# First tiles, first weights and the last tile's end in another order: an encoder block with attention and a gated convolution on eight cores

**Profiler page.** The page is one execution under the profiler, slowest core; times in us unless marked ns, Lnnn a source line. Parts: engine busy times, 40 slices in busy tenths (PEclk is TensorE's granted clock), DMA queues, the critical chain, the costliest instruction groups (busy, mean ns, idle before and its releaser), DMA issues.

```text
span 1550.0 us, 34955 instructions; the slowest of 8 cores (1539.2 to 1550.0 us)
## 1 busy us (share of the span) xinstructions
PE 1497.8 (97%) x13457; PEld 960.2 (62%) x13696; DVE 547.9 (35%) x1179; ACT 806.5 (52%) x1167; POOL 122.3 (8%) x188
## 2 busy tenths in 40 slices
PE   5899999999999999999999999999999999999997
PEld 3445444666676776777767777677776776444443
DVE  4576435413322243223322242123421333233333
ACT  4553453455666566666666666656666567111111
POOL 1111122000000000000000100000000011000000
PEclk9999999999999999999999999999999999999999
DMA  9778988012011211201201421120120138344332
GB/s 213 211 197 191 257 205 203 20 22 47 10 22 24 54 22 22 49 10 41 48 9 22 78 54 22 22 49 11 41 49 9 22 61 163 132 156 163 149 150 109
DMA packets 30437, 129.39 MB, mean 83 GB/s; under 512 B 3762, under 2 KB 6210, under 8 KB 21570
## 3 DMA queue, kind: packets, MB, share of 16 engines
q0 software_dynamic: 12096, 44.05, 17.0%
q1 hardware_dynamic: 18180, 83.09, 15.6%
HBM read 154.39 MB, written 16.78 MB: 110 GB/s over the span
## 4 chain that ended last, share of the span: by engine, by line
PE 92%; DMA 3%; DVE 2%; issue 2%; ACT 0%; POOL 0%; DVEq 0%; SPq 0%; POOLq 0%; ACTq 0%
PE PS L559 27%; PE PS L592 15%; PE PS L534 15%; PE PS L744 14%; PE PS L579 14%; PE PS L505 5%; DMA MIX<-wkv 2%; DMA MIX<-x_own 2%; DVE MIX L952 1%; PE PS L471 1%; PE PS L528 0%; PE PS L521 0%; PE PS L566 0%; DVE MIX L968 0%; ACT PG L889 0%
## 5 line engine op out<-in xcount | busy, mean ns | idle before, releaser
L889 ACT ACTIVATE PG<-PS,SMALL 128x1024 bf16<-128x1024 f32 x512 | 570.1, 1114 | 374.7 <-PE PS L579 374.1
L559 PE MATMUL PS<-HN,WR 128*128 128x512 bf16 x1751 | 438.9, 379 | 2.5
L592 PE MATMUL PS<-V,PG 128*128 128x129 bf16 x4096 | 316.7, 220 | 1.9 <-ACT PG L889 1.8
L592 PEld LDWEIGHTS PS<-V,PG 128*128 128x128 bf16 x4096 | 267.1, 98 | 80.2 <-issue 3.8
L559 PEld LDWEIGHTS PS<-HN,WR 128*128 128x128 bf16 x1792 | 171.4, 98 | 191.9
L534 PEld LDWEIGHTS PS<-WQA,HN 128*128 128x128 bf16 x4096 | 245.9, 98 | 44.6
L534 PE MATMUL PS<-WQA,HN 128*128 128x128 bf16 x4096 | 264.6, 219 | 0.0
L744 PE MATMUL PS<-HN,MIX 128*128 128x512 bf16 x754 | 175.0, 379 | 0.7
L579 PE MATMUL PS<-OGQ,KT 128*128 128x512 bf16 x435 | 135.7, 379 | 4.0
L579 PE MATMUL PS<-QT,KT 128*128 128x512 bf16 x433 | 135.1, 379 | 4.2
L744 PEld LDWEIGHTS PS<-HN,MIX 128*128 128x128 bf16 x768 | 75.1, 98 | 90.6
(11 more groups left out here) (136 smaller groups left out, 1189.5 us busy)
## 6 DMA issues: line engine op xcount, KB each, us to landing
WR<-wcv POOLq DMA_DIRECT2D x28, 512.0 KB, 5.2
MIX<-x_oth SPq DMA_DIRECT2D x11, 1024.0 KB, 10.4
MIX<-x_own SPq DMA_DIRECT2D x10, 1024.0 KB, 8.7
WQA<-x_own SPq DMA_DIRECT2D x10, 1024.0 KB, 6.8
TAB<-tabq SPq DMA_DIRECT2D x32, 256.0 KB, 3.1
PG<-x_own SPq DMA_DIRECT2D x6, 1024.0 KB, 4.8
HN<-wout POOLq DMA_DIRECT2D x12, 512.0 KB, 11.7
WR<-x_own SPq DMA_DIRECT2D x6, 1024.0 KB, 4.8
```

Source lines behind the costliest of these rows:

```text
L559: ins = pe.matmul(out=PS[:, conv_bank(n), :], lhsT=WC[w_home(wi)][:, kc, :], rhs=HN[:, b, kc, :], start=(kc == 0), stop=(kc == KC - 1))
L592: ins = pe.matmul(out=PS[:, 4 + qt // 2, (qt % 2) * 256:(qt % 2) * 256 + 129], lhsT=PT[e % 3][:, i, qt * 128:(qt + 1) * 128], rhs=V1[:, h ...
L889: act.activation(out=PT[e % 3], in_=PS[:, 2 * (e % 2):2 * (e % 2) + 2, :], func=AF.Exp, bias=NEGB, scale=1.0).then_inc(a_ex, 1)
```

**Timings so far.**

| what | value |
|---|---|
| time, median of 3 runs | 1549.41 us (1548.54 to 1549.85) |
| profiled execution | 1551.53 us, span of its slowest core (core 0) 1550.0 us |
| spans of cores 0 to 7 | 1550.0, 1545.0, 1540.1, 1545.4, 1539.2, 1541.4, 1545.8, 1540.6 us |
| busy share of core 0 | TensorE 97%, ScalarE 52%, VectorE 35%, GpSimd 8% |
| core 0, 0 to 10, 10 to 20, 20 to 30 us | TensorE busy 5.17, 1.96, 5.96 us; DMA share 0.66, 0.99, 1.04 |
| core 0, 30 to 40, 40 to 50, 50 to 60 us | TensorE busy 9.95, 9.16, 5.12 us; DMA share 0.98, 0.98, 0.58; granted clock in the last 0.66 |
| core 4, the transposes at 50.21 us | 1.38 us of idle time before them |

**Task.**

```python
hn = rmsnorm(h, norm_in)
proj = einsum('bsd,de->bse', hn, w_in)          # 2048 -> 6656
q, k, v, g_attn, cb, cc, cx, g_conv = split(proj)   # 1024, 256, 256, 1024, 4 x 1024
q = rope(rmsnorm(q)) * 128 ** -0.5;  k = rope(rmsnorm(k))     # 8 query heads, 2 kv heads
attn = softmax(q @ k.T) @ v * silu(g_attn)      # over all 4096 keys
conv = cb * conv3(cc * cx) * silu(g_conv)       # width 3 along the sequence, per channel
h = h + concat(attn, conv) @ w_out
return rmsnorm(h, norm_final)
```

**Change tried.** The first x tiles are issued ahead of everything else, with the gain rows and the identity issued from ScalarE's queue; the four weight transfers for K and V are issued one after each of the tiles 0 to 2 (the last two after tile 2). VectorE copies the gain rows instead of ScalarE, and scales a tile ahead of the copy of the tile before. The halo is front 6 instead of 4; the first two convolution products and K and V of a tile come ahead of the next tile's transposes. The gain for the other half's weights waits for a quarter of the last own product at a time. Block 0 does two half fills between its first scores and its first values, of which one came ahead of the scores before; block 31 does one half fill in nearly every step. At the end the final gain is multiplied in ahead of the row's scale, and ScalarE does two of the four scalings.

```diff
...
 NFR = NKT + 1
-HALO = 4
+HALO = 6
 NPAIR = NKT // 2
...
-S1_COUNT = {4: 1, 5: 1, 17: 2, 18: 2, 19: 2}
+S1_COUNT = {3: 1, 4: 1, 17: 2, 18: 2, 19: 2}
 S1_COUNT.update({f: 1 for f in list(range(8, 17)) + list(range(20, NFR))})
 S1_FIRST = {f: sum(S1_COUNT.get(i, 0) for i in range(f)) for f in range(-1, NFR)}
-S1_HALO = {5: 0, 23: 1}
+S1_HALO = {7: 0, 23: 1}
 XT_AT = {8: (0,), 9: (1,), 10: (2,), 11: (3,), 12: (4,), 13: (5,), 15: (6,), 16: (8, 9), 17: (7,)}
...
     if k == NBLK - 1:
-        return 0 if s == 0 else min(n, 3 + s)
+        return min(n, s + 1) if s else 0
     return 0 if s == 0 else 4 + (n - 4) * (s - 1) // (NST - 1)
...
-FIRST_HALVES = 7
+FIRST_HALVES = 6
...
                     sp.wait_ge(v_hn, front_of(t - 4 if t <= 6 else t - 3) + 1)
+                if f == 4:
+                    sp.wait_ge(d_wkv[1], 16)
                 if f == 5:
-                    sp.wait_ge(d_wkv[1], 16)
-                if f == 6:
-                    sp.wait_ge(d_wkv[3], 16)
+                    sp.wait_ge(d_wkv[2], 16)
+                if f == 7:
+                    wait_x(sp, 5)
                 done = d_xh if f == HALO else d_x3 if f == 3 else d_x[ring(f) % 3]
...
-            sp.dma_start(out=GROW[0], in_=grow_d).then_inc(d_gb, 16)
-            sp.dma_start(out=IDF, in_=ident_d).then_inc(d_id, 16)
-            for f in range(5):
+            for f in range(4):
                 load_x(f)
+            load_x(HALO)
             for dst, src in ((GQ[:, :], gq_d), (GK, gk_d), (CONVW, convw_d), (CONVB, convb_d)):
                 sp.dma_start(out=dst, in_=src).then_inc(d_const, 16)
+            load_tabk(0)
             sp.dma_start(out=GCOL, in_=gcol_d).then_inc(d_gcol, 16)
-            for f in range(5, NFR):
+            for f in range(4, NFR):
+                if f == HALO:
+                    continue
                 if f == NOT + 1:
...
                 load_x(f)
-                if f == 6:
-                    load_tabk(0)
                 if f == 7:
...
             t = NOT - 1
-            for db in range(4):
+            for db in (0, 2, 1, 3):
                 c = slice(db * 512, (db + 1) * 512)
-                sp.wait_ge(v_yo, t + db + 1)
+                if db < 2:
+                    sp.wait_ge(v_yo, t + db + 1)
+                else:
+                    sp.wait_ge(a_yo, db - 1)
                 sp.dma_start(out=y[t * 128:(t + 1) * 128, c], in_=XO[t % 3][:, c]).then_inc(d_y[t % 3], 16)
...
                                     start=(kc == 0), stop=(kc == KC - 1))
+                    if t == NOT - 1 and kc in (3, 7, 11):
+                        ins.then_inc(s_kq, 1)
                 if 3 in quarters:
...
             front_transposes(1)
+            front_transposes(2)
             kv_project(1, (0,))
-            front_transposes(2)
             kv_project(2, (0,))
-            kv_project(1, (1,))
-            kv_project(2, (1,))
-            kv_project(3, (0, 1))
             front_transposes(3)
+            kv_project(3, (0,))
             for i in range(1, 4):
+                kv_project(i, (1,))
+            kv_project(4, (0, 1))
+            for i in range(1, 5):
                 kv_project(i, (2,))
-            kv_project(4, (0, 1, 2))
-            front_transposes(4)
             for i in range(1, 5):
                 kv_project(i, (3,))
-            for f in range(4, NFR):
+            front_transposes(4)
+            conv_project(0, range(KC))
+            kv_project(5)
+            front_transposes(5)
+            conv_project(1, range(KC))
+            kv_project(6)
+            front_transposes(6)
+            pe.wait_ge(v_ht, 7)
+            k_transposes(0, 5)
+            for f in range(6, NFR):
                 if f < NOT:
...
                         pe.wait_ge(v_halo, S1_HALO[f - 1] + 1)
-                    if f >= 6 and f % 2 == 0:
+                    if f % 2 == 0:
                         pe.wait_ge(a_kt, (f - 6) // 2 + 1)
                     front_transposes(f + 1)
-                if f > 4 and f != NOT + 1:
+                if f > 6 and f != NOT + 1:
                     kv_project(f)
-                if f >= 5 and f % 2 == 1:
+                if f % 2 == 1:
                     pe.wait_ge(v_ht, min(f + 2, NOT + 1))
...
             for k in range(NBLK):
+                first = 0 if k else 8
                 for s in range(NST):
...
                         scores(e + 1)
-                    for hq in range(max(fill_upto(k, s), 0 if k else FIRST_HALVES), fill_upto(k, s + 1)):
+                    for hq in range(max(fill_upto(k, s), first if e else FIRST_HALVES),
+                                    max(fill_upto(k, s + 1), first)):
                         fill(k, *divmod(hq, 8))
...
+            act.dma_start(out=GROW[0], in_=grow_d).then_inc(d_gb, 16)
+            act.dma_start(out=IDF, in_=ident_d).then_inc(d_id, 16)
             act.wait_ge(d_gb, 16)
...
             act.wait_ge(a_warm, 1)
-            front_square(0)
-            for b in range(4):
-                act.wait_ge(s_gb, b + 1)
-                act.copy(out=GB[:, b * 512:(b + 1) * 512], in_=PS[:, b, :]).then_inc(a_gb, 1)
-            front_square(1)
-            front_square(2)
+            for f in range(3):
+                front_square(f)
             front_copy(0)
+            front_square(3)
+            front_copy(1)
             for f in range(NFR):
...
                     conv_evict(n)
-                if f < NOT:
+                if 1 <= f < NOT:
                     front_copy(f + 1)
-                if f >= 3 and f % 2 == 1:
+                if 2 <= f <= 7:
+                    front_square(f + 2)
+                if f == 2:
+                    v_copy(0)
+                    k_squares(0)
+                if f >= 5 and f % 2 == 1:
                     v_copy((f - 3) // 2)
                     k_squares((f - 3) // 2)
-                if f + 3 <= NOT:
+                if 7 <= f <= NOT - 3:
                     front_square(f + 3)
...
                                func=AF.Square, accum_out=RL[:, db:db + 1]).then_inc(a_osq, 1)
+            act.wait_ge(p_opow, NOT)
+            act.wait_ge(v_xg, 4)
+            for db in (2, 3):
+                c = slice(db * 512, (db + 1) * 512)
+                act.activation(out=XO[(NOT - 1) % 3][:, c], in_=XO[(NOT - 1) % 3][:, c], func=AF.Copy,
+                               scale=RL[:, 7:8]).then_inc(a_yo, 1)
...
                     dve.wait_ge(s_tr, f - 1)
-                if f == 0:
-                    dve.wait_ge(a_gb, 4)
                 dve.scalar_tensor_tensor(out=HNB[f % 2][0:n, :], in0=x_buf(f)[0:n, :],
...
                     dve.wait_ge(d_gcol, 16)
+                if c < 3:
+                    dve.wait_ge(s_kq, c + 1)
+                else:
                     dve.wait_ge(s_kv, NOT)
...
             dve.tensor_copy(out=IDENT[:, :], in_=IDF).then_inc(v_id, 1)
+            for b in range(4):
+                dve.wait_ge(s_gb, b + 1)
+                ch(dve.tensor_copy(out=GB[:, b * 512:(b + 1) * 512], in_=PS[:, b, :]))
+            ch_wait()
             front_ms(0)
             front_scale(0)
-            front_copy(0)
-            front_ms(1)
-            front_scale(1)
-            for f in range(NFR):
+            for f in range(1, 4):
+                front_ms(f)
+                front_scale(f)
+                front_copy(f - 1)
+            for f in range(2, NFR):
+                if f < 8:
+                    front_copy(f + 1)
                 if f + 2 <= NOT:
...
                     conv_evict(n)
-                if f < NOT:
+                if 8 <= f < NOT:
                     front_copy(f + 1)
...
                     dve.wait_ge(v_const, 1)
-                if f >= 3 and f % 2 == 1:
+                if f == 2:
+                    qk_ms(0)
+                    k_post(0)
+                if f >= 5 and f % 2 == 1:
                     qk_ms((f - 3) // 2)
-                if f >= 4 and f % 2 == 0:
+                if f >= 6 and f % 2 == 0:
                     k_post((f - 4) // 2)
...
                                          op=ALU.add))
+                if db >= 1:
+                    c = slice((db - 1) * 512, db * 512)
+                    dve.tensor_tensor(out=xo[:, c], in0=xo[:, c], in1=GFIN[:, c], op=ALU.mult).then_inc(v_xg, 1)
             dve.wait_ge(a_osq, t + 4)
...
                               op0=ALU.add, op1=ALU.mult).then_inc(v_oms, 1)
+            dve.tensor_tensor(out=xo[:, 1536:2048], in0=xo[:, 1536:2048], in1=GFIN[:, 1536:2048],
+                              op=ALU.mult).then_inc(v_xg, 1)
             dve.wait_ge(p_opow, t + 1)
-            dve.wait_ge(v_oa, t + 4)
-            for db in range(4):
+            dve.wait_ge(v_xg, 4)
+            for db in (0, 1):
                 c = slice(db * 512, (db + 1) * 512)
-                dve.scalar_tensor_tensor(out=xo[:, c], in0=xo[:, c], scalar=RL[:, 7:8], in1=GFIN[:, c],
-                                         op0=ALU.mult, op1=ALU.mult).then_inc(v_yo, 1)
```

(34 more changed lines are left out.)

**Estimate beforehand.** TensorE, busy 97% of the span, was taken to bound the kernel. Terms of 5 + 3 + 2 + 0.9 + 0.8 gave 11.7 us for core 0, cut to 9.5 for the slowest core: 1540 us, between 1534 and 1546.

**Outcome.** The edit cost 1.4% of the run time.

The change makes the kernel slower: 1571.34 us (median of 4 runs, 1569.85 to 1571.92) against 1549.16 us for the kernel before, a ratio of 1.0142 (95% interval 1.0126 to 1.0158). That is 22.2 us more, and the predicted range ended at 1546 us. In some runs of the later experiments a die showed a lower granted clock than the other; for these the undisturbed runs or the cores of the undisturbed die are given.

What follows compares the result with a forecast made beforehand.

Steps and rivals of the forecast that it cites:

- K and V as free filling: Ahead of the transposes at 54.66 us on core 0: K and V work fills the 5.45 us wait, sparing clock loss; about 5 us.
- First waits: Transposes of the first two tiles, waiting 5.76 and 4.38 us: gain copies off ScalarE and earlier scaling win 3 us.
- The way to a slower time: Early weights delay tiles 1 to 3 and convolution weights some 5 us; TensorE waits, clock down: 1554 us; slower 0.03.
- The weights' gain by quarters: TensorE's wait of 2.6 us for the weights' gain: release by quarters removes most of it, say 2 us.
- The half fills ahead of the first values: TensorE's waits ahead of the first values: two half fills cover up to 0.9 us.
- The end: Behind the last product: four scalings become two on each of two engines, but issuing stores takes 2.32 us; about 0.8 us.

**Why the prediction was wrong.**

**The main cause.** The new order of the engines' lists from tile 4 on makes the kernel slower. With these lists and the halo's place put back, and all else of the change kept, it took 1547.4 to 1548.8 us, 0.9997 times the kernel before; with the change it took 1571.3. Two losses lie in these lists. The larger is the order of the work: with the identity and the first convolution weights issued early in both, cores on undisturbed dies took 1555.2 to 1558.2 us with the changed lists and 1538.8 to 1543.4 with the lists put back, about 15 us. The smaller is that GpSimd's new list issues the first convolution weights late, which cost the slowest core about 10 us: with the identity early, 1557.8 to 1568.5 us on the cores with late weights and 1555.2 to 1558.2 with early ones. Together they come to more than the 22.2 us lost, since the rest of the change seems to win: with the lists put back and the identity early it took 1543.3 to 1544.0 us, though the interval of that ratio (0.9901 to 1.0070) holds 1.

On core 4, where TensorE waited only 2.5 us for those weights, 18 of the 22.7 us lost lie between the transposes of tile 4 and those of tile 8: 25.8 us before and 43.7 after. The DMA share was 0.16 from 60 to 80 us on the slowest core, so the transfers did not fill that time. There the fronts ran one at a time: transposes, copy, square, mean, power, scaling, then the next transposes, 8.72 us from those of tile 6 to those of tile 7, with TensorE idle for 6.86 us.

**The step that failed: K and V as free filling, 5 us won.** I took the wait ahead of tile 5's transposes (5.45 us on core 0) as a hole that K and V of tile 4 fill, and counted 5 us. That wait went, but waits of 5.21 and 6.86 us came ahead of tiles 6 and 7. I also called K and V ready in that wait, from 49.21 to 54.66 us. The trace before shows otherwise: VectorE copied its half of tile 4 to HN only at 51.03 us, behind the mean of tile 5.

```profile
50.93 0.15 DVE L942 TENSOR_SCALAR SMALL<-SMALL 128x1 f32<-128x1 f32 x1 [5.79 <-ACT MIX L767]
51.03 0.69 DVE L960 COPY HN<-PS 128x1024 bf16<-128x1024 bf16 x1
```

The larger error is another. A front's transposes also start the preparation of those behind: they set its copies free, and on ScalarE's changed list the square of the very next front stands behind that copy, where before it was the square of the front after the next. Putting products of 3.6 us ahead of the transposes delays this chain, and the products are missing later. In a kernel with the old lists, K and V of tiles 4 and 5 put ahead of the transposes cost some 11 us (1543.3 to 1544.0 against 1553.5 to 1555.8), with a new wait of 3.45 us ahead of tile 7's transposes on core 0. How the 15 us split between K and V, the later squares and the halo's new place stays open: in the changed kernel with early transfers, one K and V product moved back between the transposes won nothing (1560.9 to 1561.6 us).

The Trainium skill, "PSUM — Partial Sum Buffer", section "Engine vs sequencer instructions", says that the queues of ScalarE, VectorE and GpSimd are strictly first in, first out. The trace agrees: on core 2, tile 6 had landed by 48.5 us, but its square ran only at 74.35, behind the halo's copy at 74.16. On core 4 that square started at 49.91 us before the change and at 66.07 after it.

**First waits, 3 of 10 us: nothing in the change as made.** I counted 3 us for scaling ahead of copies and for taking the gain copies off ScalarE. The two first waits did shrink, from 5.76 and 4.38 us on the slowest core before to 4.45 and 1.97 on the slowest after. But the gain products ahead of them moved from 4.83 to 13.39 us, because the identity landed late; tile 4's transposes began at 46.7 to 48.4 us, by core, where they had begun at 44.0 to 45.6. With the identity early they began at 43.1 to 44.9 us, less than 1 us sooner than before. I had put no price on issuing the identity from ScalarE's queue. It costs 4 us with the old lists (1547.4 to 1548.8 against 1543.3 to 1544.0 us), but at most 2 in the changed kernel, where TensorE then waits longer for the late convolution weights (8.89 us on one core).

**The way to a slower time was seen, and given too small a chance.** I wrote that convolution, now ahead of the next tile, would wait for its weights with the clock down, at 1554 us, and gave slower 3 in 100. On the slowest core that wait was 6.76 us, and the product took 6.40 us instead of 3.62, with a granted clock of 0.57 from 50 to 60 us. But this is the smaller of the two losses, and its reason was another: the convolution product stood there before the change too (45.59 us on core 0). GpSimd now issues its weights behind the power of tile 4, at 42.45 us where it had been 33.14. The transfer itself took 13.3 us, between the 8.0 and 14.7 us of the first two in the kernel before. Issued ahead of that power, with the identity early, they were there in time.

**The clock.** After the waits of 5.21 and 6.86 us the transposes took 1.87 us instead of 1.06: the lower of the two levels (1.2 and 2.4 GHz). From 80 to 100 us the granted clock was 0.67, where the kernel before had 1.00. Waits I counted as won came back with this loss added.

**The small terms.** The weights' gain by quarters was right: 2.6 us of wait became 0.7, and I had said 2. The half fills ahead of the first values were right too: TensorE's idle time before the values' products went from 1.9 to 1.1 us in all, and I had said 0.9. The end, counted at 0.8 us, won nothing: the last scaling ended 1.1 us sooner behind the last product, but the span 0.3 us later (10.2 and 9.9). The issue of the last stores ended 5.5 us behind the last product instead of 6.0, and the span ended 4.7 us behind that instead of 3.9.

**What to carry to other kernels.**

Before a wait is filled by moving work ahead, ask what the instruction now pushed back sets free, and follow that chain to the next use: in this kernel the step that feeds the pipeline had to go ahead of the work that merely fills it. Where several engines each run a list in order, read how many items ahead each one prepares; a list that prepares the next item behind the copy of the last turns overlap into a sum. A list that also issues transfers holds them up with its other work, as GpSimd's powers did here. A small transfer that everything waits for is issued before the large ones.

**What the runs showed of the hardware.**

A second queue did not shield a small transfer. The identity (64 KB) was issued at 1.51 us from ScalarE's queue, between tiles of 1 MB from SyncE's, and landed after 11.3 us; issued ahead of the tiles, in the kernel before, it took 2.2. The Trainium skill, "DMA: Bandwidth & Descriptors", section "Issuing engines are not separate DMA queues", says that transfers of all issuing engines run on the same 16 DMA engines and interleave; the trace agrees. How they take turns no run here shows.

On every core GpSimd's last power took 0.86 us beside a VectorE multiplication that the change put there, and 0.55 us in the kernel before. That the one slowed the other is a reading: no run took the multiplication away.
